# Extra matmuls of the constants in TensorE's waits: a two-layer decoder trunk on one core

**Trace summary.** How to read it: one execution, slowest core, us unless ns; L and a number is a source line. 1 busy time by engine, 2 the same in 40 slices (tenths; PEclk the granted TensorE clock), 3 DMA queues, 4 the chain that set the end, 5 groups by cost and what they waited for, 6 DMA issues and landing times.

```text
span 1508.7 us, 18952 instructions
## 1 busy us (share of the span) xinstructions
PE 1396.2 (93%) x6295; PEld 1134.9 (75%) x6295; DVE 1265.3 (84%) x1483; ACT 833.9 (55%) x752; POOL 96.7 (6%) x46
## 2 busy tenths in 40 slices
PE   4898977999978999978999999999999999999994
PEld 1687756888857777767888888888888888888883
DVE  6999777666779946877989999899898988989985
ACT  1452333334333335444767777677776777776762
POOL 0026020000023122000000000000000000000000
PEclk8899988999989999978999999999999999999997
DMA  9998656677636765854999999999999999999941
GB/s 319 355 352 251 224 168 223 210 242 246 228 123 221 262 227 181 281 193 150 362 344 344 370 336 350 355 336 370 340 348 366 329 360 350 342 369 332 352 178 43
DMA packets 296307, 427.36 MB, mean 283 GB/s; under 512 B 16528, under 2 KB 220312, under 8 KB 296256
## 3 DMA queue, kind: packets, MB, share of 16 engines
q1 hardware_dynamic: 295440, 424.04, 82.7%
q0 software_dynamic: 816, 2.69, 0.7%
HBM read 425.64 MB, written 1.05 MB: 283 GB/s over the span
## 4 chain that ended last, share of the span: by engine, by line
PE 78%; DVE 13%; issue 3%; ACT 3%; SPq 1%; DMA 1%; DVEq 0%; ACTq 0%
PE bank L1266 16%; PE bank L1268 16%; PE bank L1267 16%; PE bank L1284 7%; PE bank L1286 7%; PE bank L1285 7%; DVE acc L778 3%; PE bank L1549 2%; DVE lo L755 2%; PE bank L1443 1%; DVE val_t L838 1%; DVE x_sb L876 1%; ACT hi L422 1%; SPq L338 1%; PE bank L1557 1%
## 5 line engine op out<-in xcount | busy, mean ns | idle before, releaser
L1144 DVE TENSOR_TENSOR lo<-raw,hi 128x2048 fp32r<-128x2048 f32 x261 | 594.9, 2291 | 70.2 <-ACT hi L422 62.4
L422 ACT ACTIVATE hi<-raw 128x2048 fp32r<-128x2048 f32 x261 | 500.5, 1921 | 137.9 <-PE bank L1268 106.4
L1266 PE MATMUL bank<-hi,h_hi 128*128 128x512 f32 x1200 | 480.1, 400 | 36.3 <-DVE h_lo L846 16.3
L1267 PE MATMUL bank<-lo,h_hi 128*128 128x512 f32 x1200 | 473.7, 395 | 0.0
L1268 PE MATMUL bank<-hi,h_lo 128*128 128x512 f32 x1200 | 473.3, 394 | 0.0
L1266 PEld LDWEIGHTS bank<-hi,h_hi 128*128 128x128 f32 x1200 | 229.3, 191 | 89.4 <-DVE h_lo L846 18.0
L416 ACT ACTIVATE hi<-raw 128x2048 fp32r<-128x2048 f32 x92 | 175.7, 1916 | 185.9 <-PE bank L1268 113.4
L1268 PEld LDWEIGHTS bank<-hi,h_lo 128*128 128x128 f32 x1200 | 229.2, 191 | 48.8
L1267 PEld LDWEIGHTS bank<-lo,h_hi 128*128 128x128 f32 x1200 | 229.2, 191 | 48.2 <-issue 1.7
L1284 PE MATMUL bank<-hi,a_hi 128*128 128x512 f32 x568 | 232.2, 409 | 6.0 <-DVE a_lo L972 3.1
L755 DVE TENSOR_TENSOR lo<-raw,hi 128x2048 fp32r<-128x2048 f32 x80 | 186.6, 2340 | 46.1 <-ACT hi L416 46.1
(11 more groups left out here) (174 smaller groups left out, 780.4 us busy)
## 6 DMA issues: line engine op xcount, KB each, us to landing
raw<-in_moe_w_gate_up SPq DMA_DIRECT2D x352, 512.0 KB, 6.2
raw<-in_moe_w_down SPq DMA_DIRECT2D x88, 1024.0 KB, 7.4
raw<-in_ada_w SPq DMA_DIRECT2D x48, 1024.0 KB, 5.3
raw<-in_ret_w_in SPq DMA_DIRECT2D x24, 1024.0 KB, 5.8
raw<-in_ffn_w_gate_up SPq DMA_DIRECT2D x44, 512.0 KB, 4.9
raw<-in_sgu_w_in SPq DMA_DIRECT2D x16, 1024.0 KB, 14.6
raw<-in_ffn_w_down SPq DMA_DIRECT2D x11, 1024.0 KB, 5.0
raw<-in_sgu_w_out SPq DMA_DIRECT2D x8, 1024.0 KB, 4.9
```

What stands on the lines that cost most here:

```text
L422: nc.scalar.activation(hi[w % SPLIT_RING][:], raw[k][:], copy).then_inc(split_hi, 1)
L1144: V.tensor_tensor(lo[w % SPLIT_RING][:], raw[k][:], hi[w % SPLIT_RING][:].bitcast(f32), ALU.subtract).then_inc(units_dve, 1)
L1266: mm(bank[b][:], ah, wh[:, cols], start=kt == 0, stop=False)
L1267: mm(bank[b][:], ah, wl[:, cols], start=False, stop=False)
```

**Starting point.**

| | before |
|---|---|
| median of 3 runs | 1508.87 us (1507.46 to 1509.01) |
| profiled execution, own time | 1510.44 us |
| its span | 1508.7 us |
| mean granted TensorE clock | 0.96 |
| busy: PE / DVE / ACT / POOL | 1396.2 / 1265.3 / 833.9 / 96.7 us |
| chain that ended last, by engine | PE 78%, DVE 13%, issue 3%, ACT 3% |
| DMA | 427.36 MB, mean 283 GB/s |

**Task.**

```python
mod = silu(c) @ ada_w[i] + ada_b[i]          # 6 x 1024: shift, scale, gate, twice
h = rmsnorm(x, mix_norm_g[i]) * (1 + s1) + sh1
y = chunked_sgu(h, ...) if i == 0 else retention(h, ...)
x = x + g1 * y
h = rmsnorm(x, ffn_norm_g[i]) * (1 + s2) + sh2
y = swiglu(h, ...) if i == 0 else moe_swiglu(h, ...)   # 2816 wide; 8 experts, top 2
x = x + g2 * y
# after both layers
return rmsnorm(x, final_norm_g)
```

**Change tried.** A helper issues `n` float32 matmuls of the 128 x 512 constants by the identity into a bank of PSUM that nothing reads at that moment. It is called, always with bank 2, ahead of waits of TensorE: in `first_block` before the wait for the first chunk (4, and 6 in the first norm) and, in the later norms, before the transposes of the second chunk (4); in the dense FFN before unit A of step 1 (5); in the router's chain behind the transposes of each chunk (3 and 2), before the position sums (2), before the gather (2) and before the first expert (2). Nothing else is altered.

```diff
+            def stay_busy(n, b):
+
+                for _ in range(n):
+                    mm(bank[b][:], ident, cst[:].rearrange("p k n -> p (k n)"), start=True, stop=True)
+
...
                 for c in range(NCH):
+                    if c == 0:
+                        stay_busy(4 if k else 6, 2)
                     pe.wait_ge(h_ready, 4 * k + 2 * c + 2)
                     for half in range(2):
...
                         elif half == 0 and k:
+                            stay_busy(4, 2)
                             norm_transposes(k, 1)
...
                 if kind == "A":
+                    if s == 1:
+                        stay_busy(5, 2)
                     pe.wait_ge(act_ready, s)
...
             for c in range(NCH):
                 norm_transposes(3, c)
+                stay_busy(3 if c == 0 else 2, 2)
                 pe.wait_ge(val_ready, 12 + 2 * c + 2)
                 pe.wait_ge(s_wr, 32)
...
             pe.wait_ge(mod_ready, 24)
+            stay_busy(2, 2)
             pe.wait_ge(sel_ready, 1)
...
+            stay_busy(2, 2)
             pe.wait_ge(slots_ready, 1)
...
             gather(1)
+            stay_busy(2, 2)
             with pe.Fori(0, NE) as e:
```

**Forecast.** The prediction took TensorE at its low clock to be on the path in the router's chain. About 7 us there, plus half of FFN step 1's 1.6 and 0.3 in the norms, gave 8 us less: 1501.0 us, range 1496.5 to 1506.0.

**Outcome.** Change in run time: -0.64%.

The changed kernel takes 1500.04 us (median of 4 runs, 1497.27 to 1500.65) beside 1508.94 us (median of 4): ratio 0.9936, 95% interval 0.9920 to 0.9952, so 7 to 12 us less. The profiled pair, spans of 1498.1 and 1508.7 us, differs by 10.6 us.

A forecast was written before the change was run, and what follows sets the result against it.

The forecast's parts named there:

- The chain's sum (7 us): Router's chain through the first expert: holding TensorE's clock high saves about 7 us, after 1 to 2 us for another clock fall.
- The waits were long enough: Waits of TensorE: an added matmul costs about 0.85 us at high clock, so two or three fit into 1.9 to 4.1 us.
- The strongest way to the other side: Clock stays low at added matmuls, 1.7 us each; three router waits overrun by 1.4 us each, start delayed too: 1513 us.
- FFN step 1 (0.8 us counted): Dense FFN, eight low-clock matmuls after a 5.50 us wait: 1.6 us to gain, half counted because VectorE sets the next step.
- The later norms (0.3 us counted): Two later norms: first chunk's gain dies waiting for the second's xn; added matmuls end over 3 us early, clock low: 0.3 us.
- The start: Beginning of the kernel: limited by DMA, at a share of 1.05, so the added matmuls gain nothing there.
- What is won at 690 us is kept: Experts: ScalarE waits for TensorE's matmuls and no DMA heads a wait, so the gain at 690 us reaches the end.

**Why the prediction was right, and where a step was off.**

The forecast was 1501.0 us, 8 us less, and 1500.04 us was measured, against 1508.94 us before. The main cause of the outcome is the clock of TensorE in the router's chain, the alternation of TensorE and VectorE from 660 to 690 us: with the added matmuls in the router's chain alone the kernel took 1501.13 us against 1508.35, and the stretch from the chain's first scale and shift to the first expert's first scatter took 29.93 us instead of 37.34 (in two other kernels whose chain was unchanged it took 37.18 and 35.25, so at least 5.3 of the 7.4 us lie outside its own spread). The same groups made of 8-column matmuls kept TensorE busy without a gap from 668 to 688 us at a granted clock of 0.50, and the kernel took 1510.05 us. So it is the higher clock that pays, and not the mere issue of work to TensorE. That the total fits to 1 us is partly luck: an execution of the kernel before spreads over 7 us, and of the 10.6 us between the two traces 1.6 us are a dip of the clock that comes and goes by itself.

**The chain's sum (7 us) was right.** It read the clock of the kernel before as low all through the chain, which it was up to 687.7 us, the last microsecond of the gather. The forecast counted the stretches of TensorE between two VectorE steps at their high-clock length, 7.7 to 8.3 us by its own terms, and took off 1 to 2 us for one fall of the clock; that makes 5.7 to 7.3, and 7 is near its upper end. Measured: up to the second chunk's values 1.37 us (counted 1.0 to 1.6), its logits 0.95 (1.2), position sums 0.95 (1.0), gather 2.58 (2.8), first expert 1.56 (1.7), together 7.41. The fall came where it was put, in the router's first batch of 8-column matmuls: the transposes behind it still took 1.97 us, in a window of 4 us with a mean granted clock of 0.58. The fall cost less than was taken off: where twice as many matmuls kept the clock high there, the transposes took 1.07 us, 0.9 less. The smaller deduction makes up for terms that were each a little high. The Trainium skill, TensorE: Matmul & The Clock Gate, Part 1, says that the clock is throttled by default and that activity releases the throttle. The trace agrees for the added 512-column matmuls: from 668 to 684 us the granted clock was 1.00, where it was 0.50 from 664 to 684 us before. With 8-column matmuls in the same places it was 0.50 from 664 to 688 us.

**The waits were long enough (right).** The forecast put one added matmul at 0.85 us and let groups of two or three fit their waits. A group of two takes 1.96 us at the high clock, and the waits that it fills were 1.9 to 2.2 us; idle time before the gather went from 1.96 to 0.27 us. The margin is small: with twice the matmuls in each group of the chain, 3.7 of the 7.4 us were lost.

**The strongest way to the other side did not happen, but its price was real.** The forecast's way to a slower kernel was that the groups are reached at the low clock, where each matmul costs 1.7 us and a group of two overruns its wait by 1.4 us. With only the last two groups of the chain left in, the first of them was reached at 1.2 GHz, took 3.71 us instead of 1.96 and overran by 1.4 us, as priced. But it happened once and not at each group, as the clock rose near the end of that group, and the kernel took 1505.56 us against 1508.83. The earlier groups pay partly by letting the later ones run at the high clock: with them the gather's step brings 2.58 us, without them 1.2.

**FFN step 1 (0.8 us counted): the place was right, the halving was not.** The forecast took 1.6 us and halved it because VectorE sets the next step. In the traces the product of step 1 follows that of step 0 after 13.95 to 13.97 us with the group and after 15.54 us before, so the whole 1.6 us arrives there. How much of it is left at step 2 depends on where the clock falls: from the product of step 0 to that of step 2 it is 28.9 us in two kernels with the group and 29.6 to 30.5 us in five without, a gain of 0.7 to 1.6 us. That the 0.8 counted lies in this range is luck. With the group of step 1 as the only one the kernel took 1508.33 us against 1508.35, at most 2.0 us less by the interval. The whole change's trace has 27.3 us over the two steps: it also lacks the eight low matmuls of step 2. That is no effect of the change, as the kernel with all groups but the router's runs the same instructions up to there and has them.

**The later norms (0.3 us counted): small as forecast, one step missed.** The forecast said that the gain on the first chunk dies in the wait for the second chunk's scaled values; it does. At the norm of 210 us the first chunk's scaling comes 1.24 us later than before, for a reason ahead of it, at 158 us (six matmuls at the low clock where there were none), and the second chunk's 1.26 us, so nothing was won between. It also said that the second group ends over 3 us before that wait does and leaves the clock low. The idle time is 3.49 us, but the transposes behind it still ran at the high clock at 210 us (1.10 us) and at the low one at 430 us (1.87 us). In the kernel with all groups but the router's they ran high in both norms (1.09 and 1.12 us). So the step failed in three places of four. From the second scaling at 210 us to the product of step 0 it is 16.0 and 16.4 us in the two kernels with these groups and 16.5 to 17.7 us in six without, so 0.3 us may be too little there; the timed runs do not resolve it.

**The start: nothing, as forecast.** The six matmuls of the first norm let the first block run at the high clock from its start at 45.6 us, but at 60 us both kernels stand within 0.06 us of each other (a VectorE instruction starts at 60.77 us before and 60.71 after), while VectorE is busy 4.00 of 4.00 us and the DMA share is 1.05.

**What is won at 690 us is kept (right).** The difference is 10.28 us at the first expert's first scatter and 10.6 at the end; in the experts TensorE is what ScalarE waits for, 102.5 us after and 102.6 before, and no DMA heads a wait.

What stays open: how the 2 us or so beyond the router's chain divide between FFN step 1 and the two later norms. All groups outside the chain together gave a ratio of 0.9989 (0.9979 to 0.9998), and parts of that are smaller than these runs resolve.

**What to carry to other kernels.**

Where TensorE and another engine hand a chain to and fro in waits of some microseconds, look at the granted clock: here a clock of 0.50 made the TensorE stretches of the chain 1.7 to 1.9 times as long (gather 6.40 instead of 3.81 us, router batch 3.58 instead of 1.85), and idle TensorE time could be spent on 512-column dummy matmuls to avoid that; 8-column ones did not do it. Sum only the stretches that another engine waits for, price each group at the clock at which it will be reached, and cut the groups to end before their wait does; expect no gain where the next wait is set by another engine. In a large kernel, compare by aligned instructions of the traces as well as by total time, and do not count a dip that also comes and goes in unchanged stretches.

**What the hardware showed beyond this.**

A busy TensorE ran at the low clock for 20 us on end. With 8-column matmuls in the waits it was busy 4.00 of 4.00 us in each window from 668 to 688 us, with router batches, eight transposes, the position sums and the beginning of the gather between them, and was granted 0.50; the clock rose at 690 us, late in the gather. Two added 512-column float32 matmuls, reached low at 679.56 us in the kernel with the last two groups alone, ended at the high clock at 683 us, and the gather behind them took 3.73 us.

The instant of a rise or fall is not a function of the work alone. At 158 to 163 us, where both kernels run the same instructions, the first matmuls of the down phase took 0.40 us before and 0.63 us after, and the work behind them came 1.3 us later (VectorE's split starts at 167.32 and 168.59). The change's six matmuls at 40 us are no reason: the kernel with all groups but the router's has them too and ran the same matmuls in 0.40 us. Window view before, then after, of the same stretch:

```profile
156.00:160.00 4.00, 3.07 (x13) 0.67 0.13 49
160.00:164.00 4.00, 4.00 (x20) 1.00 0.19 23
...
156.00:160.00 4.00, 3.10 (x12) 0.50 0.16 64
160.00:164.00 4.00, 4.00 (x14) 0.73 0.18 22
```

The Trainium skill, TensorE: Matmul & The Clock Gate, Part 1, says that the number of slow matmuls behind a start varies from run to run of one kernel. This case agrees: none in two kernels and six in the third at this place, though two of the three have the same instructions up to there. That is a likely source of the 7 us over which 25 runs of the kernel before spread (1504.24 to 1511.31), which was not tested by itself.
